# Gated linear attention: values projected before queries and keys in the opening, and copies, mask and silu issued before the decay work in a block's first slot

## The edit

In VectorE's program the copy of the second half of the values and the mask of a slot come before the decay references of the next block, and in ScalarE's program the exponentials come after silu, the squares of the output and the copy of the transposed output. In the opening, the values' weights are requested first and the queries' and keys' second, and the value projections of the samples and of tile 0, with their copies, come before the query and key projections. The order of the ring of banks is changed to match.

```diff
--- before.py
+++ after.py
@@ -195,8 +195,9 @@
         self.pos = 0
         self.user = [None] * 4
         self.total = {"act": 0, "dve": 0}
-        order = gla_front("S") + gla_front(0) + gla_qk("S") + gla_qk(0) + gla_front(1)
-        order += [(kind, t, half) for kind in "vr" for t in ("S", 0) for half in range(2)]
+        order = gla_front("S") + gla_front(0) + [("v", t, half) for t in ("S", 0) for half in range(2)]
+        order += gla_qk("S") + gla_qk(0) + gla_front(1)
+        order += [("r", t, half) for t in ("S", 0) for half in range(2)]
         order += self.sample(0)
         for t in range(TILES - 1):
             order += self.vr(t + 1) + [("U", t, p) for p in range(2)]
@@ -635,6 +636,9 @@
     pe.wait_ge(s.win_gl, 32)
     for use in gla_front("S") + gla_front(0):
         proj(use)
+    pe.wait_ge(s.win_v, 16)
+    vr("v", "S")
+    vr("v", 0)
     for p in range(5, 7):
         hn_trans(p)
     pe.wait_ge(s.win_qk, 16)
@@ -652,9 +656,6 @@
     ins.then_inc(s.att_full, 1)
     for use in gla_front(1):
         proj(use)
-    pe.wait_ge(s.win_v, 16)
-    vr("v", "S")
-    vr("v", 0)
     pe.wait_ge(s.win_r, 16)
     vr("r", "S")
     vr("r", 0)
@@ -795,6 +796,8 @@
         front(b)
     for p in range(6, 8):
         prenorm(p)
+    v_copy("S")
+    v_copy(0)
     act.wait_ge(s.dref, 1)
     act.activation(out=m.Es[:, :, :], in_=m.Gs[:, :, :], func=AF.Exp, scale=-1.0 / 16).then_inc(s.gexp, 1)
     act.wait_ge(s.gexp, 1)
@@ -808,8 +811,6 @@
     act.copy(out=m.kdsS[:, :, :], in_=m.tb[0:64, 0:H, :]).then_inc(s.kinT, 1)
     gl_copy(1)
     front(1)
-    v_copy("S")
-    v_copy(0)
     silu("S")
     silu(0)
     prenorm(10)
@@ -820,12 +821,12 @@
         v_copy(t + 1)
         act.wait_ge(s.tb_full, TRANS[("kin", t + 1)] + 1)
         act.copy(out=m.kinT[t % 2][:, :, :], in_=m.tb[:, 0:H, :]).then_inc(s.kinT, 1)
-        if t % 4 == 0 and t // 4 < 3:
-            decays(t // 4 + 1)
         silu(t + 1)
         o_square(t)
         if t > 0:
             o_copy(t - 1)
+        if t % 4 == 0 and t // 4 < 3:
+            decays(t // 4 + 1)
         if t % 4 == 2 and t // 4 < 2:
             gl_copy(t // 4 + 2)
         if t + 11 <= TILES:
@@ -1014,12 +1015,12 @@
     for t in range(TILES - 1):
         if t > 1:
             postnorm(t - 2)
+        v_copy(t + 1)
+        mask(t)
         if t % 4 == 0 and t // 4 < 3:
             chunk_refs(t // 4 + 1)
             for p in range(2):
                 d_ref(t // 4 + 1, p)
-        v_copy(t + 1)
-        mask(t)
         scans = t % 4 == 3 and t // 4 < 2
         if scans:
             for h in range(2):
@@ -1134,9 +1135,9 @@
     pool.wait_ge(s.setup, 1)
     for p in range(3):
         rstd_pre(p)
+    pool.dma_start(out=m.wv[:, :, :], in_=T["gla_w_in"][0][:, 1024:2048].rearrange("(c p) n -> p c n", p=128)).then_inc(s.win_v, 16)
+    rstd_pre(3)
     pool.dma_start(out=m.wqk[:, :, :], in_=T["gla_w_in"][0][:, 0:1024].rearrange("(c p) n -> p c n", p=128)).then_inc(s.win_qk, 16)
-    rstd_pre(3)
-    pool.dma_start(out=m.wv[:, :, :], in_=T["gla_w_in"][0][:, 1024:2048].rearrange("(c p) n -> p c n", p=128)).then_inc(s.win_v, 16)
     rstd_pre(4)
     pool.dma_start(out=m.wr[:, :, :], in_=T["gla_w_in"][0][:, 2048:3072].rearrange("(c p) n -> p c n", p=128)).then_inc(s.win_r, 16)
     for p in range(5, 10):
```

## What the kernel has to compute

```python
def _gla_mixer(xn, h0, w_in, w_gate_up, b_gate, g_head, w_out):
    proj = xn @ w_in                                  # q 512, k 512, v 1024, r 1024, gl 16 columns
    q, k, v, r, gl = jnp.split(proj, [...], axis=-1)
    gk = jax.nn.log_sigmoid(gl @ w_gate_up + b_gate) / 16
    o, h = _gla_chunked(q, k, v, gk, h0)
    o = _rmsnorm(o, g_head) * jax.nn.silu(r)
    return o @ w_out, h

def _gla_chunked(q, k, v, g, h0):                     # chunks of 64 tokens
    bcum = jnp.cumsum(g)
    q_in, k_in = q * jnp.exp(bcum - b_ref), k * jnp.exp(b_ref - bcum)
    att = jnp.where(mask, q_in @ k_in.T, 0.0)
    o = att @ v + (q * jnp.exp(bcum)) @ h_prev
    h = exp(b_last) * h_prev + (k * jnp.exp(b_last - bcum)).T @ v
```

## Where the time went without the edit

| | |
|---|---|
| measured time, median of 3 (range) | 1835.41 us (1835.37 to 1837.82) |
| profiled execution, its own time | 1836.05 us |
| its span on the slowest core (all cores) | 1834.2 us (1816.4 to 1834.2) |
| granted TensorE clock, by core | 0.938 to 0.952 |
| busy, share of the span: PE, DVE, ACT, POOL | 88%, 47%, 43%, 41% |
| chain that ended last: PE, DVE, issue, ACT | 73%, 10%, 6%, 5% |

### Its profile

How to read it: one execution, slowest core, us unless ns; L and a number is a source line. 1 busy time by engine, 2 the same in 40 slices (tenths; PEclk the granted TensorE clock), 3 DMA queues, 4 the chain that set the end, 5 groups by cost and what they waited for, 6 DMA issues and landing times.

```text
span 1834.2 us, 28711 instructions; the slowest of 8 cores (1816.4 to 1834.2 us)
## 1 busy us (share of the span) xinstructions
PE 1616.6 (88%) x9357; PEld 815.2 (44%) x9472; DVE 870.2 (47%) x1134; ACT 784.6 (43%) x1543; POOL 758.5 (41%) x721
## 2 busy tenths in 40 slices
PE   2878787987599999999996988898999999999996
PEld 1433343444345444444452454444444455444443
DVE  4454646654301776664345467746530422343235
ACT  4254445454264422442543554433356244223553
POOL 2064444685448787666433023536530000000034
PEclk9789888999799999999997987799999999999998
DMA  9932332454823443333554175454432122221145
GB/s 192 178 107 88 109 104 98 150 167 116 240 47 65 88 83 73 80 85 78 138 184 166 40 142 160 129 127 135 142 104 47 24 47 34 36 47 24 36 148 184
DMA packets 103406, 194.64 MB, mean 106 GB/s; under 512 B 9872, under 2 KB 54048, under 8 KB 103264
## 3 DMA queue, kind: packets, MB, share of 16 engines
q1 hardware_dynamic: 68320, 140.19, 24.0%
q0 software_dynamic: 33712, 48.29, 16.9%
q10 hardware_dynamic: 1232, 4.33, 0.6%
HBM read 179.19 MB, written 61.87 MB: 131 GB/s over the span
## 4 chain that ended last, share of the span: by engine, by line
PE 73%; DVE 10%; issue 6%; ACT 5%; DMA 2%; POOL 2%; SPq 1%; POOLq 0%; ACTq 0%; DVEq 0%
PE psd_m L1627 25%; PE psu_m L1607 22%; PE ring_g L553 5%; PE big_s L2109 4%; PE ring_g L542 3%; PE ring_g L629 3%; PE big_s L1976 3%; DVE hn_m L2371 1%; DMA S_g<-xp 1%; DVE mt_s L2364 1%; DVE S_g L943 1%; PE big_s L2060 1%; PE big_s L2058 1%; DVE facc_m L1706 1%; DVE og_g L927 1%
## 5 line engine op out<-in xcount | busy, mean ns | idle before, releaser
L1716 DVE TENSOR_TENSOR facc_m<-psd_m,facc_m 128x1024 f32<-128x1024 f32 (+1 forms) x204 | 249.8, 1224 | 528.7 <-PE psd_m L1627 528.6
L1607 PE MATMUL psu_m<-hT_m,wu_m 128*128 128x424 bf16 (+3 forms) x2552 | 468.3, 344 | 13.8 <-ACT ar_m L1659 13.1
L1627 PE MATMUL psd_m<-wd_m,aT_m 128*128 128x512 bf16 (+1 forms) x2126 | 469.6, 379 | 5.3 <-ACT facc_m L1673 2.6
L1659 ACT ACTIVATE ar_m<-psu_m 128x424 bf16<-128x424 f32 (+4 forms) x320 | 166.2, 522 | 455.1 <-PE psu_m L1607 452.6
L1607 PEld LDWEIGHTS psu_m<-hT_m,wu_m 128*128 128x128 bf16 x2560 | 249.4, 99 | 229.8 <-issue 26.2
L1627 PEld LDWEIGHTS psd_m<-wd_m,aT_m 128*128 128x128 bf16 (+1 forms) x2176 | 211.5, 98 | 261.3 <-issue 41.3
L1650 ACT ACTIVATE aT_m<-ar_m 128x424 bf16<-128x424 bf16 (+4 forms) x320 | 168.2, 546 | 1.7 <-ACT qtab_m L1426 1.7
L1763 POOL TENSOR_TENSOR facc_m<-facc_m,xt_m 128x1024 f32<-128x1024 f32 (+1 forms) x34 | 80.0, 2352 | 144.8 <-DVE facc_m L1706 144.8
L1726 POOL DMA_DIRECT2D wu_m<-w_up x32 | 24.9, 781 | 190.9 <-PE psu_m L1607 185.0
L1729 POOL DMA_DIRECT2D wd_m<-w_down x16 | 12.4, 777 | 209.2 <-PE psd_m L1627 191.1
L1377 POOL TENSOR_TENSOR qar_m<-qar_m 128x512 bf16<-128x512 f32 x64 | 83.4, 1303 | 30.6 <-DMA xb_dr<-qar_m 14.3
(11 more groups left out here) (359 smaller groups left out, 2325.6 us busy)
## 6 DMA issues: line engine op xcount, KB each, us to landing
wu_m<-w_up POOLq DMA_DIRECT2D x32, 512.0 KB, 7.4
wd_m<-w_down POOLq DMA_DIRECT2D x16, 1024.0 KB, 9.3
xr_g<-xp SPq DMA_DIRECT2D x17, 512.0 KB, 5.2
S_g<-sg SPq DMA_DIRECT2D x16, 512.0 KB, 3.9
glas<-S_g SPq DMA_DIRECT2D x16, 512.0 KB, 3.9
xt_m<-xa_p SPq DMA_DIRECT2D x16, 512.0 KB, 5.8
xb_p<-facc_m SPq DMA_DIRECT2D x16, 512.0 KB, 3.7
xr_s<-xb_p SPq DMA_DIRECT2D x16, 512.0 KB, 4.8
```

Of the source, the lines that this page charges most:

```text
L1607: ins = pe.matmul(m.psu[k % 2][:, 0:n], lhsT=m.wu[w % 2][:, kc, f % 4 * 128:(f % 4 + 1) * 128], rhs=m.hT[:, kc, t0:t0 + n], start=(kc == 0 ...
L1627: ins = pe.matmul(m.psd[kd % 2][0:n, half * 512:(half + 1) * 512], lhsT=a_rows(m, b, bi, f, i), rhs=m.wd[(b + f // 4) % 2][:, f % 4, half ...
L1659: act.activation(out=m.ar[k % 2][:, 0:n], in_=m.psu[k % 2][:, 0:n], func=AF.Relu).then_inc(s.relu, 1)
L1716: dve.tensor_tensor(out=m.facc[0:n, i, :], in0=m.psd[kd % 2][0:n, :], in1=m.facc[0:n, i, :], op=ALU.add).then_inc(s.f, 1)
```

## On the chip

Run time went down by 1.2%.

The changed kernel took 1813.9 us (median, 1812.59 to 1814.06) against 1836.12 us of the kernel before on the same chip: 22.2 us less, ratio 0.9877 with a 95% interval of 0.9861 to 0.9892. The forecast was 1823 us.

The account below looks back on a forecast made before the run. TensorE was taken to set the pace in the GLA stage wherever it does not wait. Opening 4 us plus first slots 8 us gave 12 us, all on the chain: 1835.4 - 12 gives 1823 us, range 1814 to 1833.

Parts of the forecast that it names:

- the direction: Whole kernel: faster by over 0.2% at chance 0.80, within 0.2% at 0.13, slower by over 0.2% at 0.07.
- the opening: Start of GLA: 9.8 us of values' projections move into TensorE's idle stretch, query and key projections start later; 4 us net gained.
- The reason given for the delay: Opening: query and key weights, now requested second, land near 54 us, so their projections start some 6 us later.
- I take half as lost: 8 us gained: Blocks' first slots: of 16.5 us of TensorE's waits removed, half is given back, leaving 8 us gained.
- the slots' term: Blocks' first slots in GLA: 8 us gained, added to the opening's 4 us.
- The waits named: TensorE's waits in slots 0 and 4 and a further slot: 8.8 us for the mask, 4.1 and 3.63 us for silu.
- The other loss named: Blocks' first slots: exponentials come later for the keys' products; part of the half given back, with no size of its own.
- The way to a slower kernel: Query and key weights land near 69 us, costing 20 us against 9.8 saved, and slots give back all gains: 1845 us.

## Looking back

### Why the prediction was wrong

**The main cause.** The changed kernel took 1813.9 us against 1836.12, 22.2 us less, and most of it comes from the first slots of the blocks (slots 0, 4 and 8), where TensorE no longer waits for the mask, for silu and for the copy of the output behind work that only the next block needs. With the two orders in the slots changed alone, the kernel took 1815.27 us against 1833.81, and slots 0, 4 and 8 shrank from 78.0 to 62.2 us together, as in the full change. In slots 4 and 8 neither order does much by itself: the mask alone moved makes them 0.9 us longer together, silu alone moved makes them 1.5 us shorter, both together 9.8 us. Two chains hold TensorE there, references to mask on VectorE, and references to exponentials to silu, squares and copy on ScalarE. Shortening one leaves TensorE waiting for the other: with the mask alone moved, the wait for silu in slot 4 grew from 1.99 to 8.26 us and ended where it had. In slot 0 the mask was not late before, and silu alone moved gives 6.3 us.

**Right: the direction and the opening.** It was said that the values' projections fit into an idle stretch, that the query and key projections start some 6 us later, and that 4 us net remain. They started 5.5 us later on core 2 (52.84 against 47.36 us), and with the opening changed alone the kernel took 1829.29 us against 1833.81 (ratio 0.9955 to 0.9995). Slot 0 starts 4.9 us earlier in this pair of traces and some 3 us earlier over all the traces, so the 4 us are borne out no closer than that. The reason given for the delay, the landing of the query and key weights near 54 us, was near but did not end the wait: they landed at 52.0 us, and the transposes ahead of the projections waited until 52.03 us for VectorE's copy of a transposed tile, which stands behind its copies of the values.

**Wrong in size: "I take half as lost: 8 us gained".** This is the step that failed: the slots' term of the sum was 8 us, and they gained 15.8. The waits named were 16.5 us (8.8 for the mask, 4.1 and 3.6 for silu). That half is given back was worked out from no row, and it came close: the wait for the state update behind the references is 8.5 us in the changed kernel. The other loss named, exponentials that come late for the keys' products, did not show: that wait is 0.5 us in both kernels. What the sum lacked were two terms.

- *A third wait, 1.9 us.* In slot 4 TensorE also waited 1.88 us for ScalarE's copy of the output, which stood behind the exponentials as silu did. Net waiting fell by 16.5 + 1.9 - 8.5 = 9.9 us.
- *Slow matmuls, some 6 us.* The prediction put them at nothing, without a word on them. On core 2 they are 3.0 us in slot 0, 1.5 us in slot 4 and 1.4 us in slot 8. In slot 0 they are a term of their own: with TensorE kept busy in its 3.6 us wait, and the wait itself left, the slot fell from 20.5 to 17.5 us at a granted clock of 1.00 in place of 0.83. The clock there goes from a mix of the two levels, 1.2 and 2.4 GHz, to 2.4 GHz throughout. The page "TensorE: Matmul & The Clock Gate" of the Trainium skill, section "HAM oscillation — how this bites in real kernels", says that a matmul kernel which pauses between bursts starts the next burst at the lower clock; by that rule the trace agrees, with 16 matmuls of 512 columns at 5.80 us behind the gap and 3.61 us in the changed kernel.
- In slots 4 and 8 the clock is not the missing term in this way: with TensorE kept busy in the same waits they gained 1.1 and 0 us, and the waits for silu and what follows ended as late in the slots as before (silu after 14.0 us in both, against 13.9 and 14.0). There the slow matmuls ran while ScalarE's chain was still going, so they hid part of the true wait. The sum of waits in slot 4 fell by 4.4 us, but the last release of TensorE, counted from the slot's start, moved from 16.8 to 10.9 us, by 5.9. A sum of waits reads too little where slow work stands between them.

**The way to a slower kernel did not come.** It was that the query and key weights land as late as the third request had (49.4 us) and that the slots give back all that they gain. The query and key weights landed 33.1 us after their request, like the second request before (35.3 us), and the slots gave back 8.5 us.

**The range.** It was 1814 to 1833 us, and its lower end lay 0.1 us above the measured 1813.9. With the slots' two missing terms, 4 + 15.8 us, the same sum gives 1816 us. The last 2 us are not assigned: they are of the size by which slots 6 and 7 differ between traces.

### What to carry to other kernels

Where several waits of one engine stand in a stretch, follow the chain that releases the last of them and count its move from the stretch's start; the waits one by one give too little, and an order moved on one engine alone can be worth little or nothing until the parallel chain on the other engine is moved too. Work that the next stage does not need goes behind everything whose result TensorE is about to wait for, on each engine that takes part. If an idle gap ends in slow matmuls, their excess belongs in the sum when TensorE sets the pace behind the gap, and not when another engine's chain covers them.

### What the runs showed of the hardware

- Small operations of VectorE on two inputs (128 x 32 elements, 0.2 us in the opening) took 0.9 to 2.3 us when they began beside a GpSimd operation on SBUF, and ended with it. In slot 8 with silu's order moved alone (core 0), L879 ran from 292.74 to 295.08 us and GpSimd's L1106 until 295.03; the next, L881, ended at 296.08 us and GpSimd's L1131 at 296.04. The page "SBUF — State Buffer" of the Trainium skill, section "SBUF: two separate sides", says that a VectorE operation with two SBUF inputs and a GpSimd operation that reads SBUF exclude each other from one port pair, and that the one that starts first holds it for its whole instruction. By that rule, these rows agree: each of the two GpSimd operations began before the VectorE operation beside it. The references took 3.6 us in the opening (42.46 to 46.09 us, kernel before), 6.9 us in slot 4 before and 8.9 us in this slot 8.
- Filling idle gaps with matmuls raised the granted clock where they were put, from 0.86 and 0.85 to 1.00 in slots 4 and 8, and the kernel gained nothing measurable (1812.7 against 1813.9 us): slots 6 and 12 were 1.3 and 1.7 us longer at 0.83 and 0.91. Why the low clock came there was not isolated.
- Slots in which nothing was changed came in several lengths, on the same kernel: slot 6 at 29.6, 30.9 or 31.5 us and slot 7 at 20.6 or 22.0 us before, on different cores of one execution. With the slots' orders changed alone, slot 6 was the long one (31.4 us) on six cores of eight, in the changed kernel on none. So a difference of this size between two traces is no effect of a change, even on most cores, unless it comes back in other traces.
